# Sparse attention in a decoder layer: both key groups of one branch at a time, with scaled probabilities and the branches summed in PSUM

**Profile.** How to read it: one execution, slowest core, us unless ns; L and a number is a source line. 1 busy time by engine, 2 the same in 40 slices (tenths; PEclk the granted TensorE clock), 3 DMA queues, 4 the chain that set the end, 5 groups by cost and what they waited for, 6 DMA issues and landing times.

```text
span 928.8 us, 9891 instructions; the slowest of 8 cores (919.8 to 928.8 us)
## 1 busy us (share of the span) xinstructions
PE 785.1 (85%) x3884; PEld 624.6 (67%) x3884; DVE 694.4 (75%) x555; ACT 583.9 (63%) x469; POOL 85.5 (9%) x61
## 2 busy tenths in 40 slices
PE   4898999998999999489999899977777777767775
PEld 3677888777786778378987787655555555445554
DVE  4869743367666887699896699977787877777875
ACT  5854433354656765776676689776766666666674
POOL 0123004000000039910000000000000000000000
PEclk9999999999999999989999999999999999999998
DMA  8876475878887986698999899999999999999992
GB/s 273 289 249 224 149 223 190 261 254 269 274 315 217 344 301 227 229 308 308 323 346 354 280 340 344 350 329 348 348 344 327 345 343 348 336 341 344 343 340 120
DMA packets 38782, 273.96 MB, mean 295 GB/s; under 512 B 4432, under 2 KB 4944, under 8 KB 5712
## 3 DMA queue, kind: packets, MB, share of 16 engines
q1 hardware_dynamic: 37440, 271.14, 85.9%
q10 hardware_dynamic: 1296, 2.18, 0.8%
HBM read 272.78 MB, written 0.52 MB: 294 GB/s over the span
## 4 chain that ended last, share of the span: by engine, by line
DMA 39%; PE 35%; DVE 12%; ACT 6%; POOL 5%; issue 2%; SPq 1%; ACTq 0%; POOLq 0%
DMA raw<-w_out 15%; DVE lo L910 8%; DMA raw<-w_up 7%; DMA raw<-w_gt 7%; DMA raw<-w_kv 6%; PE banks L484 6%; PE banks L508 6%; ACT hi L729 5%; PE banks L510 5%; PE banks L509 5%; PE banks L485 5%; DMA raw<-w_merge 2%; PE banks L521 2%; POOL sqm_one L1170 2%; POOL sqm_sum L1173 2%
## 5 line engine op out<-in xcount | busy, mean ns | idle before, releaser
L910 DVE TENSOR_TENSOR lo<-raw,hi 128x2048 fp32r<-128x2048 f32 (+1 forms) x257 | 576.3, 2260 | 182.0 <-ACT hi L729 180.8
L729 ACT ACTIVATE hi<-raw 128x2048 fp32r<-128x2048 f32 (+1 forms) x257 | 472.7, 1852 | 232.6 <-PE banks L510 47.2
L484 PE MATMUL banks<-hi,st_b 128*128 128x512 f32 x416 | 170.5, 410 | 50.5 <-DVE lo L910 37.3
L485 PE MATMUL banks<-lo,st_b 128*128 128x512 f32 x416 | 164.0, 394 | 0.0
L484 PEld LDWEIGHTS banks<-hi,st_b 128*128 128x128 f32 x416 | 78.5, 189 | 86.9 <-issue 65.1
L484 PE MATMUL banks<-hi,ff_st 128*128 128x512 f32 x176 | 72.7, 413 | 35.7 <-DVE lo L910 18.2
L508 PE MATMUL banks<-h_hi,hi 128*128 128x512 f32 x192 | 77.2, 402 | 23.5 <-DVE h_lo L914 13.7
L484 PE MATMUL banks<-hi,st_a 128*128 128x512 f32 x208 | 84.9, 408 | 5.0 <-DVE lo L910 4.5
L485 PEld LDWEIGHTS banks<-lo,st_b 128*128 128x128 f32 x416 | 78.8, 189 | 14.0
L485 PE MATMUL banks<-lo,st_a 128*128 128x512 f32 x208 | 82.1, 395 | 0.0
L510 PE MATMUL banks<-h_hi,lo 128*128 128x512 f32 x192 | 76.5, 398 | 0.0
(11 more groups left out here) (199 smaller groups left out, 856.5 us busy)
## 6 DMA issues: line engine op xcount, KB each, us to landing
raw<-w_gt SPq DMA_DIRECT2D x44, 1024.0 KB, 32.0
raw<-w_up SPq DMA_DIRECT2D x44, 1024.0 KB, 32.4
raw<-w_out SPq DMA_DIRECT2D x44, 1024.0 KB, 33.7
raw<-w_merge SPq DMA_DIRECT2D x32, 1024.0 KB, 10.0
raw<-w_mix SPq DMA_DIRECT2D x16, 1024.0 KB, 11.5
raw<-w_kv SPq DMA_DIRECT2D x12, 1024.0 KB, 7.8
raw<-w_v SPq DMA_DIRECT2D x8, 1024.0 KB, 9.1
raw<-w_q SPq DMA_DIRECT2D x8, 1024.0 KB, 8.9
```

What stands on the lines that cost most here:

```text
L484: pe.matmul(acc((name, j)), st, w_hi[:, 512 * i:512 * i + 512], start=k == 0, stop=False)
L485: mm = pe.matmul(acc((name, j)), st, w_lo[:, 512 * i:512 * i + 512], start=False, stop=k == kn - 1)
L729: act.activation(hi[i % HI_SLOTS][:, part], raw[SLOT[s]][:, part], ACT.Copy).then_inc(hi_done, 1)
L910: dve.tensor_tensor(lo[SLOT[s]][:, part], raw[SLOT[s]][:, part], hi[i % HI_SLOTS][:, part].bitcast(F32), ALU.subtract).then_inc(lo_done, 1)
```

**Starting point.**

| what | before |
|---|---|
| median of 3 runs | 938.2 us (937.53 to 966.75) |
| the profiled execution | 930.59 us; span of the profiled core 928.8 us |
| busy share of the span: TensorE, VectorE, ScalarE, GpSimd | 85%, 75%, 63%, 9% |
| DMA engines | 273.96 MB, 295 GB/s mean |
| chain that ended last: DMA, TensorE, VectorE, ScalarE, GpSimd | 39%, 35%, 12%, 6%, 5% |
| exponential of one branch, L859 / copy of turned probabilities, L852 | 720 ns / 595 ns |
| start of the transposes of the second, third and fourth tile, L682 | 311.03, 320.00, 329.98 us |

**Task.**

```python
h = rmsnorm(x, norm_mix_g); proj = h @ w_in
q, kv, nsa_g, u, v, merge_g = split(proj)          # 16 heads of 64, 4 key groups, 6 K/V streams
kc, vc = compress_blocks(k stream), compress_blocks(v stream)   # 32 compressed tokens
p = softmax of masked q.k                          # in fp32, per branch: compressed, selected, window
out = g0 * (p_c @ vc) + g1 * (p_s @ vs) + g2 * (p_w @ vw)       # gates g = sigmoid(nsa_g)
o_b = spatial_gating(gelu(u), gelu(v))
merged = sigmoid(gA) * (out @ w_proj_a) + sigmoid(gB) * (o_b @ w_proj_b)
x = x + merged @ w_mix_out
x = x + cross_attention(rmsnorm(x), rmsnorm(mem))  # 4 heads over 256 memory tokens
x = x + (silu(gt) * up) @ w_ffn_out                # SwiGLU
return rmsnorm(x)
```

**Modification.** A unit is now one branch of both key groups of a pair, for the same two heads of each. The two score matmuls of a unit read the upper and the lower 64 rows of the array, where before both read the same rows. VectorE computes gate over denominator and scales the probabilities in SBUF ahead of the transposes; the compressed branch's probabilities are scaled in the same way ahead of theirs. In the product the values are stationary, 64 columns for each key group, and the turned probabilities move, so that the result stands as features by tokens. Compressed, selected and window products of two units accumulate in one PSUM tile. The three VectorE operations that combined the branches, the tile they wrote and its transpose are gone, and the copy of the result comes two steps earlier.

```diff
--- before.py
+++ after.py
@@ -161,9 +161,7 @@
 S_AT, P_AT, X_AT = tiles_at(0), tiles_at(1), tiles_at(2)
 T_AT, E_AT, V_AT = tiles_at(3), tiles_at(4), tiles_at(5)
-O_AT = tiles_at(6)
-TURN_AT = {s: t // 2 for s, t in tiles_at(7).items() if t % 2}
-OUT_AT = {s: t // 2 for s, t in tiles_at(8).items() if t % 2}
+OUT_AT = {s: t // 2 for s, t in tiles_at(6).items() if t % 2}
...
+        def unit_of(u):
+
+            pair, hp, branch = u // 4, (u // 2) % 2, u % 2
+            return pair, branch, 4 * pair + 2 * hp, u - branch
...
@@ -625,7 +628,7 @@
                                            kc[rows, NC * g:NC * g + NC], start=True, stop=True)
                         mm.then_inc(cmp_scores, 1)
                     if s == CMP_AT + 3:
-                        pe.wait_ge(cmp_exp, 1)
+                        pe.wait_ge(cmp_scaled, 1)
                         for t in range(TILES):
                             mm = pe.transpose(bank[5 + t // 4][0:NC, P * (t % 4):P * (t % 4) + P], prob_c[:, t], ident)
                         mm.then_inc(cmp_turned, 1)
@@ -640,38 +643,36 @@
                             mm = pe.matmul(bank[7][:, OWN * g:OWN * g + OWN], v_tok[:, P * g:P * g + P], ws[:, g], start=True, stop=True)
                         mm.then_inc(sgu_made, 1)
                     if s in S_AT:
-                        t = S_AT[s]
-                        pair, e, q0 = tile_of(t)
-                        rows = slice(HD * e, HD * e + HD)
-                        query = q_t[rows, q0:q0 + 2].rearrange("p b t -> p (b t)")
-                        if t == 0:
+                        u = S_AT[s]
+                        pair, b, q0, _ = unit_of(u)
+                        if u == 0:
                             pe.wait_ge(kv_read, 12)
                         else:
-                            pe.wait_ge(scores_read, t)
-                        pe.matmul(bank[3], query, keys[0][rows, pair], start=True, stop=True)
-                        pe.matmul(bank[4], query, keys[1][rows, pair], start=True, stop=True).then_inc(scores_made, 1)
-                    if s in TURN_AT:
-                        pe.wait_ge(o_read, 2 * TURN_AT[s] + 2)
-                        pe.transpose(bank[7][:, 256:256 + P], o_tile[:], ident).then_inc(o_turned, 1)
+                            pe.wait_ge(scores_read, u)
+                        for e in range(2):
+                            rows = slice(HD * e, HD * e + HD)
+                            mm = pe.matmul(bank[3 + e], q_t[rows, q0:q0 + 2].rearrange("p b t -> p (b t)"), keys[b][rows, pair], start=True, stop=True)
+                        mm.then_inc(scores_made, 1)
                     if s in V_AT:
 
-                        t = V_AT[s]
-                        pair, e, q0 = tile_of(t)
-                        d = slice(P * pair + HD * e, P * pair + HD * e + HD)
-                        pe.wait_ge(kept, t + 1)
-                        if t >= 1:
-                            pe.wait_ge(o_read, t)
-                        if t >= 3 and t % 2:
-                            pe.wait_ge(oa_done, t // 2)
-                        pt = prob_t[:, t % 2]
-                        pe.matmul(bank[7][:, 0:HD], prob_ct[:, P * t:P * t + P], vc[:, d], start=True, stop=True)
-                        for b in range(2):
-                            for c in range(4):
-                                mm = pe.matmul(bank[7][:, HD * (1 + b):HD * (2 + b)], pt[:, T * b + P * c:T * b + P * c + P], vals[b][:, c, d], start=c == 0, stop=c == 3)
+                        u = V_AT[s]
+                        pair, b, q0, t0 = unit_of(u)
+                        pe.wait_ge(kept, u + 1)
+                        if b == 0:
+                            if u:
+                                pe.wait_ge(oa_done, u // 2)
+                            for e in range(2):
+                                d = slice(P * pair + HD * e, P * pair + HD * e + HD)
+                                pe.matmul(bank[7][HD * e:HD * e + HD, 0:P], vc[:, d], prob_ct[:, P * (t0 + e):P * (t0 + e) + P], start=True, stop=False)
+                        pt = prob_t[:, u % 2]
+                        for c in range(4):
+                            for e in range(2):
+                                d = slice(P * pair + HD * e, P * pair + HD * e + HD)
+                                mm = pe.matmul(bank[7][HD * e:HD * e + HD, 0:P], vals[b][:, c, d], pt[:, T * e + P * c:T * e + P * c + P], start=False, stop=b == 1 and c == 3)
                         mm.then_inc(pv_made, 1)
                     if s in T_AT:
                         t = T_AT[s]
-                        pe.wait_ge(exp_done, t + 1)
+                        pe.wait_ge(prob_scaled, t + 1)
                         if t == 0:
                             pe.wait_ge(cmp_in, 1)
                         else:
@@ -1020,7 +1021,9 @@
                         dve.wait_ge(dve_chain, n)
                         n = chain(dve.reciprocal(cmp_den[:], cmp_den[:]))
                         dve.wait_ge(dve_chain, n)
-                        chain(dve.tensor_tensor(cmp_den[:], cmp_den[:], gates[:, :, 0], ALU.mult))
+                        n = chain(dve.tensor_tensor(cmp_den[:], cmp_den[:], gates[:, :, 0], ALU.mult))
+                        dve.wait_ge(dve_chain, n)
+                        dve.tensor_tensor(prob_c[:], prob_c[:], cmp_den[:].unsqueeze(2).broadcast_to([P, TILES, NC]), ALU.mult).then_inc(cmp_scaled, 1)
                     if s == SGU_AT + 1:
 
                         dve.wait_ge(sgu_made, 1)
@@ -1042,27 +1045,24 @@
                     if s in OUT_AT:
 
                         p = OUT_AT[s]
-                        made = bank[7][:, 256:256 + P].rearrange("p (b t) -> p b t", b=2)
-                        dve.wait_ge(o_turned, p + 1)
-                        if p < TILES // 2 - 1:
-                            dve.wait_ge(pv_made, 2 * p + 3)
+                        made = bank[7][:, 0:P].rearrange("p (b t) -> p b t", b=2)
+                        dve.wait_ge(pv_made, 2 * p + 2)
                         n = chain(dve.tensor_copy(oa_st[:, 2 * p:2 * p + 2, 0], made))
                         dve.wait_ge(dve_chain, n)
                         dve.tensor_tensor(oa_st[:, 2 * p:2 * p + 2, 1], made, oa_st[:, 2 * p:2 * p + 2, 0].bitcast(F32), ALU.subtract).then_inc(oa_done, 1)
-                    if s in O_AT:
-
-                        t = O_AT[s]
-                        o = o_tile[:, HD * (t % 2):HD * (t % 2) + HD]
-                        dve.wait_ge(pv_made, t + 1)
-                        n = chain(dve.reciprocal(coef[:, t], den[:, t]))
-                        dve.wait_ge(dve_chain, n)
-                        chain(dve.tensor_tensor(coef[:, t], coef[:, t], gates[:, t, 1:3], ALU.mult))
-                        n = chain(dve.tensor_scalar(o, bank[7][:, 0:HD], cmp_den[:, t:t + 1], None, ALU.mult))
-                        dve.wait_ge(dve_chain, n)
-                        n = chain(dve.scalar_tensor_tensor(out=o, in0=bank[7][:, HD:2 * HD], scalar=coef[:, t, 0:1], in1=o, op0=ALU.mult, op1=ALU.add))
-                        dve.wait_ge(dve_chain, n)
-                        a = dve.scalar_tensor_tensor(out=o, in0=bank[7][:, 2 * HD:3 * HD], scalar=coef[:, t, 1:2], in1=o, op0=ALU.mult, op1=ALU.add)
-                        a.then_inc(o_read, 1)
+                    if s in T_AT:
+
+                        u = T_AT[s]
+                        _, branch, _, t0 = unit_of(u)
+                        dve.wait_ge(exp_done, u + 1)
+                        n = chain(dve.reciprocal(coef[:, u], den[:, u]))
+                        dve.wait_ge(dve_chain, n)
+                        n = chain(dve.tensor_tensor(coef[:, u], coef[:, u], gates[:, t0:t0 + 2, 1 + branch], ALU.mult))
+                        dve.wait_ge(dve_chain, n)
+                        for e in range(2):
+                            pr = prob[:, u % 2, T * e:T * e + T]
+                            a = dve.tensor_scalar(pr, pr, coef[:, u, e:e + 1], None, ALU.mult)
+                        a.then_inc(prob_scaled, 1)
                     if s in P_AT:
 
                         t = P_AT[s]
```

More of the change, by code:

```diff
@@ L318, in build @@
         x_sq = at("x_sq", [P, 2, 4, 2, OWN], F32, sq_at)
-        o_tile = at("o_tile", [P, P], F32, sq_at)
         sb = [keep(f"sb{i}", [P, T]) for i in range(2)]
@@ L378, in build @@
         scores_made, scores_read, exp_done = (sem(n) for n in ("scores_made", "scores_read", "exp_done"))
-        turned, kept, pv_made, o_read, o_turned, oa_done = (sem(n) for n in ("turned", "kept", "pv_made", "o_read", "o_turned", "oa_done"))
-        cmp_scores, cmp_ready, cmp_exp, cmp_turned, cmp_in = (sem(n) for n in ("cmp_scores", "cmp_ready", "cmp_exp", "cmp_turned", "cmp_in"))
+        prob_scaled, turned, kept, pv_made, oa_done = (sem(n) for n in ("prob_scaled", "turned", "kept", "pv_made", "oa_done"))
+        cmp_scores, cmp_ready, cmp_exp, cmp_scaled, cmp_turned, cmp_in = (
```

(1 more changed line is left out.)

**Estimate beforehand.** The prediction took the wait for the memory granule and then GpSimd's scaling to end the stage, with the DMA queue full. A gain of 0 to 4 us against a cost of 0 to 4 us gave 938 us, range 933 to 943.

**Effect.** New time over old: 1.0088, so slower.

The changed kernel takes 945.87 us (median of 20 runs) against 939.06 us of the kernel before (median of 20 runs beside them); the ratio is 1.0088, 95% interval 1.0074 to 1.0103. In two more comparisons its ratio was 1.0083 (1.0055 to 1.0111) and 1.0064 (1.0028 to 1.0100). Times are medians of all runs, but in some runs the cores of one die show a lower granted clock and the time is some per cent longer; the ratios leave those runs out, so they are not quotients of the medians. By the ratios the cost is 6 to 8 us, and 945.87 us lies outside the predicted range of 933 to 943. The profiled execution has a span of 942.9 us on its slowest core, against 928.8; that gap is wider than the timed one, since the profiled execution of the kernel before, 930.59 us, is faster than each of its 20 timed runs (the fastest took 934.58).

The account below looks back on a forecast made before the run.

Parts of the forecast that it names:

- TensorE would save at most 16 us, and none of it would count: Attention stage on TensorE: scores save some 8 us, products perhaps 8 us, but they don't set the stage's end.
- The scalings would close a loop of about 9.5 us, near the old spacing: Scalings ahead of the transposes: a loop of about 9.5 us a unit, against 9 to 10 us between transposes before.
- VectorE's share beside GpSimd: VectorE's added work beside GpSimd in the attention stage: could cost 0 to 4 us.
- The stage's end is set by GpSimd, and attention is done 10 us before it, so TensorE's lateness there is free: Stage end: GpSimd's last scaling ends at 387.26 us; TensorE's attention is done some 10 us before, so its time doesn't count.
- nearly nothing: Sum: earlier memory granule gives 0 to 4 us, VectorE's work beside GpSimd costs 0 to 4 us; nearly nothing left.
- The way to slower: Scalings hold up GpSimd's chain or lengthen the loop 2 us in each of eight units: about 954 us.
- Within 2%: Whole kernel: time within 2% of the kernel before, chance 0.94; faster or slower by over 2%, 0.03 each.

**Why the prediction was wrong.**

The main cause: the scaling of the probabilities was put between the exponentials and the transposes, and on VectorE behind the low half of a granule (1 MB of weights). That closed a loop through three engines, which beside GpSimd's work on the memory tokens takes longer than the old spacing of the units (10.0 us in the mean, 9.5 before). TensorE, kept waiting in it, released the weight buffers later, so that the DMA engines idled 31 to 33 us between 330 and 410 us where they had idled 22. With only the unit scalings moved one step earlier on VectorE, ahead of the low half, the kernel took 939.87 us, 0.9989 of the kernel before, where the change beside it took 944.94 us, 1.0064. The first transposes, which stand behind the compressed branch's scaling, also come about 4 us later (11.5 us after the compressed exponential, 7.4 before). The eighth unit's transposes come 7 us later against that exponential, so more than half of this stands at the start. No run takes this delay out and leaves the loop in; what is shown is that with only the unit scalings moved, which opens the loop, the cost goes though the delay stays (11.1 us).

Point by point:

- **TensorE would save at most 16 us, and none of it would count.** Right in both halves. The products fell from 16.0 to 8.8 us and the scores of both branches from 15.0 (7.9 and 7.1) to 9.1 us, some 13 us together. With no scaling at all the units came 7.8 us apart, and the time was still 0.9992 of before: the granules behind the memory tokens then wait for GpSimd. The Trainium skill, "TensorEngine Tiling (Array Packing)", section Theoretical Speedup, gives a speedup of up to 2x where one dimension is at most 64. The products, with 64 columns for each key group, agree with 1.8x.
- **The scalings would close a loop of about 9.5 us, near the old spacing.** The mechanism was right, the size too small: 10.03 us in the unit that began its transposes at 335.59 us on core 0, and 10.7 and 12.6 us in the two that follow (means over the cores). The first four gaps, mostly ahead of GpSimd's work, were 8.9 to 9.8 us, no longer than the old ones. The term that was mis-sized is VectorE's share beside GpSimd. The scaling of 128x512 was put at 0.4 to 0.57 us, and the low half at 2.3 to 2.5; the rows of the changed kernel below show medians of 0.94 and 2.82 beside GpSimd.
- **The stage's end is set by GpSimd, and attention is done 10 us before it, so TensorE's lateness there is free.** This is the step that failed, and with it the sum of "nearly nothing". The 10 us were slack against GpSimd's end alone. The DMA stream has no such slack: each buffer is refilled when TensorE has used it, not when the stage ends. Before, SyncE waited 72.8 us for TensorE and 14.6 for GpSimd between 318 and 410 us; with the change 86.0 us for TensorE and none for GpSimd. GpSimd indeed ended no later (at 391.6 to 393.7 us in three traces of the changed kernel, mean of the cores, against 394.0), and that didn't save the time: between 330 and 570 us each core moved 1.5 MB less than with the unit scalings moved, in the kernel run beside it, which is 4.5 us at 337 GB/s, and 1.8 to 2.4 MB less than in the one profile of before. From there on the DMA engines are nearly always busy, so it can't be made up.
- **The way to slower was named, a loop longer by 2 us in each of eight units, at 954 us.** The loop did lengthen, but the spacing grew by 0.4 to 0.5 us in the mean, and part of the lost DMA time came back because the kernel before also idles later (6.1 us between 410 and 570 us, 0.3 to 0.7 after).
- **Within 2% was given 0.94 and that held**, but the range of 933 to 943 us didn't.

The rows of the scaling (L1064) and of the low half (L911) in the changed kernel, core 0, first up to about the start of GpSimd's work on the memory tokens at 342.36 us and then behind it; the instructions that start at 341.0 and at 344.6 us are counted in both lines of their kind (count, then duration in ns as minimum, median and maximum, first and last start):

```profile
L1064 DVE TENSOR_SCALAR prob<-prob,coef x10: 479/486/941, 304.0 to 344.6; 128x512 f32<-128x512 f32 x10
...
L1064 DVE TENSOR_SCALAR prob<-prob,coef x7: 830/941/1029, 344.6 to 374.8; 128x512 f32<-128x512 f32 x7
```

```profile
L911 DVE TENSOR_TENSOR lo<-raw,hi x10: 2284/2290/2295, 297.9 to 341.0; 128x2048 fp32r<-128x2048 f32 x10
...
L911 DVE TENSOR_TENSOR lo<-raw,hi x10: 2279/2818/6646, 341.0 to 398.9; 128x2048 fp32r<-128x2048 f32 x10
```

What the runs leave open: the kernel with the old matmuls and the scaling was expected to be as slow as the change or slower and showed 1.0057, where the change showed 1.0064 to 1.0088. The changed kernel itself was not run beside it, and the kernel before took 946.59 us there and 938.5 to 941.7 beside the change. And the one profile of before moves 341.6 GB/s between 570 and 890 us, all others 336.6 to 338.3. The kernel with the moved unit scalings, at 0.9989, is among them with 338.3, so the rate of that one profile is not the cause. The changed kernel beside it moved 336.6, which over 320 us is 1.6 us, and no run tells where either difference comes from.

**What to carry to other kernels.**

Before a step is put between two engines, follow the loop that it closes through each engine's program order, and not only its own duration: here some 1 to 2 us of scaling brought a high half and a low half, 4 us together, into the loop, and one step's difference in place took the cost out again. Size the loop with the durations that its pieces have beside the other engines' work. An engine that ends ahead of another has slack only against that other; if its uses release the buffers of a stream that runs full for the rest of the kernel, its lateness is paid there. In such a kernel compare the bytes moved up to a given time, which tell the cost better than the end of the stage does.

**What the runs showed of the hardware.**

VectorE slows beside GpSimd, by more than was expected. The scaling's median went from 486 to 941 ns and the low half's from 2290 to 2818 ns, with a longest of 6646 ns, once GpSimd worked on the memory tokens. The Trainium skill, "SBUF — State Buffer", section Who interferes with whom, says that a VectorE instruction with two SBUF inputs contends with a GpSimd instruction that reads SBUF, and that one in a two-port mode, which a scaling can enter, contends with GpSimd too. The trace agrees, with these numbers. GpSimd's instructions are longer there as well: its squares and sums take 0.62 and 0.74 us, but up to 2.68 us in the chain of waits of the kernel before. Still, this alone is not the cost: with the unit scalings moved, 6 of the 16 on each core run beside GpSimd, with a median of 931 ns against 484 ahead of it, and the ratio is 0.9989.
